# Moving the sum of squares and its dependent steps one output block later in each half pass of the second PEER product

### What does this kernel compute?

```python
def _peer(h, wq, keys1, keys2, u_tab, v_tab):
    ...
        e = ...                                  # 128 expert numbers per token
        g = jax.nn.softmax(vals, axis=-1).astype(xb.dtype)
        a = jax.nn.gelu(jnp.einsum('nd,nhkd->nhk', xb, u_tab[e]))
        return jnp.einsum('nhk,nhkd->nd', g * a, v_tab[e])
```

### What was edited?

TensorE issues the total of the squares after block 3 instead of block 2. On VectorE the scales follow `add_up` 2 and a second `add_row` instead of standing ahead of them, and each pair of splits stands one `add_up` later; the number of operations stays as it was.

```diff
                     add_up(i, gp, 0)
                     add_up(i, gp, 1)
                     add_row(next(rows))
+                    add_up(i, gp, 2)
+                    add_row(next(rows))
                     second.scales(dve, j, ngp)
-                    add_up(i, gp, 2)
+                    add_up(i, gp, 3)
                     second.split_v(dve, j, ngp, 0)
                     second.split_v(dve, j, ngp, 1)
-                    add_up(i, gp, 3)
+                    add_up(i, gp, 4)
                     second.split_v(dve, j, ngp, 2)
                     second.split_v(dve, j, ngp, 3)
-                    add_up(i, gp, 4)
+                    add_up(i, gp, 5)
                     second.split_a(dve, j, ngp, 0)
                     second.split_a(dve, j, ngp, 1)
-                    add_up(i, gp, 5)
+                    add_up(i, gp, 6)
                     second.split_a(dve, j, ngp, 2)
                     second.split_a(dve, j, ngp, 3)
-                    add_row(next(rows))
-                    add_up(i, gp, 6)
                     add_row(next(rows))
                     add_up(i, gp, 7)
                     for k in rows:
...
                         last.then_inc(s(f"y_mm{gp}"), 1)
-                        if r == 2 and ngp is not None:
+                        if r == 3 and ngp is not None:
                             second.total(pe, j, ngp)
```

### Where does the old version spend its time?

One profiled execution on the slowest core, in us unless ns is written; L12 is line 12 of the kernel. 1 busy time (PEld: TensorE's weight loads), 2 busy tenths in 40 slices (PEclk: granted clock), 3 DMA queues, 4 the chain that ended last, 5 costly groups with the idle time before them and its releaser, 6 DMA issues. The chain is left out here.

```text
span 2384.1 us, 33549 instructions
## 1 busy us (share of the span) xinstructions
PE 2198.1 (92%) x11984; PEld 1193.9 (50%) x11984; DVE 1818.4 (76%) x3809; ACT 1257.5 (53%) x1695; POOL 431.1 (18%) x395
## 2 busy tenths in 40 slices
PE   6799998898788897999999999999999999999997
PEld 3466666443455565444555554544444444444443
DVE  2576543545576664788999999973899999999999
ACT  1466572324566762553444445766655566555653
POOL 0011110000011120022323232430122222222220
PEclk9799999898798898999999999999999999999999
DMA  9565562000565664477899999897778777887771
GB/s 392 230 210 174 188 222 81 18 18 9 205 214 190 237 231 183 161 231 249 270 349 306 349 304 351 308 352 284 294 289 312 287 294 293 310 300 291 295 285 71
DMA packets 192074, 574.29 MB, mean 241 GB/s; under 512 B 18464, under 2 KB 52032, under 8 KB 184256
## 3 DMA queue, kind: packets, MB, share of 16 engines
q1 hardware_dynamic: 113872, 329.69, 40.1%
q0 software_dynamic: 47104, 167.80, 18.9%
q10 hardware_dynamic: 30960, 75.07, 8.1%
HBM read 455.48 MB, written 117.00 MB: 240 GB/s over the span
## 5 line engine op out<-in xcount | busy, mean ns | idle before, releaser
L297 PE MATMUL u_ps<-h_hi,lin_hi 128*128 128x512 f16 x1024 | 390.4, 381 | 8.9 <-PEq L74 8.9
L297 PE MATMUL u_ps<-h_lo,lin_hi 128*128 128x512 f16 x1024 | 390.2, 381 | 0.0
L297 PE MATMUL u_ps<-h_hi,lin_lo 128*128 128x512 f16 x1024 | 390.1, 381 | 0.0
L279 DVE SCALAR_TENSOR_TENSOR lin_lo<-lin_raw,lin_wsc,lin_hi 128x1024 f16<-128x1024 f32 x132 | 169.4, 1284 | 166.5 <-ACT lin_hi L273 165.7
L1886 POOL DMA_INDIRECT row<-v_dram,picked x128 | 179.1, 1400 | 575.5 <-DVE acc L2517 448.5
L1950 POOL DMA_INDIRECT row<-u_rows_dram,picked x128 | 176.0, 1375 | 527.3 <-DVE dot_junk L2131 354.0
L273 ACT ACTIVATE lin_hi<-lin_raw,lin_wsc 128x1024 f16<-128x1024 f32 x132 | 151.1, 1146 | 192.0 <-DVE lin_wsc L138 142.0
L2388 PE MATMUL ps_w<-oh_turned,oh_buf 128*128 128x128 f16 x1024 | 224.3, 219 | 4.4 <-ACT region L2060 4.3
L2628 PE MATMUL y_ps<-region 128*128 128x512 f16 x512 | 194.0, 379 | 1.4 <-PEq L1890 1.4
L2630 PE MATMUL y_ps<-lin_hi,lin_raw 128*128 128x512 f16 x512 | 194.0, 379 | 0.0
L2630 PE MATMUL y_ps<-region 128*128 128x512 f16 x512 | 194.0, 379 | 0.0
(11 more groups left out here) (397 smaller groups left out, 4448.2 us busy)
## 6 DMA issues: line engine op xcount, KB each, us to landing
lin_raw<-w_all_dram SPq DMA_DIRECT2D x132, 512.0 KB
act_scratch<-activated ACTq DMA_DIRECT2D x128, 256.0 KB
wgt_scratch<-region ACTq DMA_DIRECT2D x64, 512.0 KB, 6.3
region<-v_dram SPq DMA_DIRECT2D x15, 2048.0 KB
oh_buf<-v_dram SPq DMA_DIRECT2D x15, 2048.0 KB
proj<-w_mod_dram SPq DMA_DIRECT2D x16, 1536.0 KB, 13.5
act_buf<-w_all_dram SPq DMA_DIRECT2D x38, 512.0 KB, 4.3
lin_hi<-split_scratch SPq DMA_DIRECT2D x64, 256.0 KB
```

The source lines that it names most:

```text
L279: nc.vector.scalar_tensor_tensor(out=self.lo[b][:], in0=self.raw[b][:], scalar=self.wsc[:, self.col(b)], in1=self.hi[b][:], op0=ALU.mult, ...
L297: last = nc.tensor.matmul(self.ps[b % 2][:, half, 0:ts.stop - ts.start], w_[:, kc, :], x_[:, kc, ts], start=(j == 0 and kc == 0), stop=(j ...
```

### How long did it take before?

| what | before |
|---|---|
| median of three executions | 2389.95 us |
| the profiled execution, its own time | 2385.92 us |
| span of its profile | 2384.1 us |
| TensorE busy, share of the span | 2198.1 us, 92% |
| VectorE busy, share of the span | 1818.4 us, 76% |
| ScalarE busy, share of the span | 1257.5 us, 53% |
| mean granted clock of TensorE | 0.967 |
| stretch of the 30 totals of the second product | 1715.0 to 2335.8 us |

### What happened to the run time?

| what | before | after |
|---|---|---|
| median of four executions | 2390.03 us | 2419.31 us |
| the profiled execution, its own time | 2385.92 us | 2420.71 us |
| span of its profile | 2384.1 us | 2418.9 us |
| stretch of the 30 totals, first to last | 1715.0 to 2335.8 us | 1720.1 to 2371.9 us |
| one half pass: that stretch / 29 | 21.41 us | 22.48 us |

A forecast was written before the change was run, and what follows sets the result against it. The prediction took a loop from TensorE's first four blocks through total, scales and last split to bound each half pass: 22.36 against 21.41 us. At 0.8 to 1.0 us more each, some 27 us, it gave 2417 us, range 2405 to 2427.

The forecast's parts named there:

- What bounded the stage before: Second product, 30 totals: TensorE and VectorE both fill a 21.41 us half pass almost completely; TensorE's 96 matmuls take 20.7 us.
- the vanished wait for ScalarE's squares: TensorE ahead of the total: 20.4 us over 28 waits, which the change takes away by giving the squares a block more.
- The margin: Last split's end to TensorE's need of it: 1.43 us before; one block of 2.59 us makes it a 1.16 us deficit.
- The sum of the loop: Half pass start through total, scales and last split to next first matmul: 10.14, at most 0.78, 11.34, about 0.1; 22.36 us.
- The gain for each half pass: Loop of 22.36 against 21.41 us, 0.78 us partly avoidable: 0.8 to 1.0 us more in each of 29 or 30.
- the row additions ahead of the scales: VectorE's earlier row additions, ahead of the scales, only fill time in which it then waits; no size given.
- The way to the other side: VectorE, not the loop, still sets the period; part of 20.4 us returns: about 2383 us; chance of over 0.2% faster 0.04.

### Why was the prediction right?

The main cause is the move of the total on TensorE. A half pass (one group of experts, 8 output blocks) now has to wait for a loop of dependencies: four output blocks, the total, VectorE's scales, the splits, and only then the next half pass. One turn of that loop measured 22.40 us, where an ordinary half pass had taken 21.10 or 21.30 us. With that move alone, and VectorE's order left as it was, the kernel took 2420.80 us against 2391.17 us before; with the full change 2419.31 us against 2390.03 us.

**What bounded the stage before.** The prediction said that TensorE and VectorE nearly fill a half pass of 21.41 us, and that the longer loop costs more than the vanished wait for ScalarE's squares gives. Both held: the wait is gone from the trace, and the time grew. The wait's size was read too large, though. The 20.4 us are waits of the loading of weights, which overlaps the matmuls. The matmuls on the two sides of the total start 0.36 us apart in the changed kernel; before, they were 0.35 to 2.02 us apart, some 14 us more in all 30 half passes.

**The margin.** The prediction read that the last split ended 1.43 us before TensorE needed it, took one block of 2.59 us from that margin and expected TensorE to wait for the split, by 1.16 us. It waits 1.18 or 1.38 us in nearly every half pass.

**The sum of the loop.** The prediction gave 10.14 us for the first four blocks, at most 0.78 us to the scales, 11.34 us from the scales to the end of the last split, and about 0.1 us to the first matmul: 22.36 us. One turn in the changed kernel measured 10.14 + 0.54 + 11.48 + 0.24 = 22.40 us. Three of the four terms were mis-sized by 0.14 to 0.24 us, and it is luck that their errors cancel. The 0.78 us held part of a wait that no longer exists; the scales' second operation mostly takes 0.31 us in the changed kernel, 0.17 us in the kernel with the total moved alone, for a reason that no run shows; and the border between split and matmul is 0.10 or 0.24 us, by buffer set.

**The gain for each half pass.** The prediction expected 0.8 to 1.0 us more in each. Ordinary half passes, with four rows added, went from 21.10 and 21.30 us to 22.20 and 22.40 us, which is 1.1 us. The sum of the loop was not too small for that. It was set against the mean of 21.41 us, which contains three half passes in which VectorE adds a fifth gathered row (22.52 us each), where the ordinary ones took 21.20 us on average. Over 29 half passes the stretch grew by 31.0 us in the profiled runs, where the prediction had 27 us; the medians differ by 29.3 us.

**Two terms that the sum did not have.** They nearly cancel, which is luck again. Behind two of the half passes with a fifth row TensorE waited 2.03 and 2.08 us for the split, its granted clock fell behind each wait, and the half passes that followed took 23.90 us each, where others of their buffer set took 22.20 us: together 3.4 us lost. On the other side the fifth row itself became cheaper: its half pass took 1.42 us more than an ordinary one of its buffer set before and 0.23, 0.64 and 0.69 us more after, since the row partly fills time in which VectorE otherwise waits for the total: 2.7 us saved in three half passes.

**VectorE's order.** The prediction said that the row additions ahead of the scales only fill time in which VectorE then waits. In the changed kernel that nearly holds: the medians with the total moved alone and with the full change are as good as equal, but ordinary half passes are 0.13 us shorter with VectorE's order left as it was. The order is not free by itself either: with the total put back after block 2 and only VectorE's order changed, the kernel took 2394.25 us, ratio 1.0017 (1.0002 to 1.0033), because an addition that needs block 2 then stands ahead of the scales.

**The way to the other side.** The prediction's rival was that VectorE goes on setting the half pass and the vanished wait brings the time to about 2383 us. That happened once the loop was short enough: with the total after block 3 but two additions of 0.66 us moved behind the splits, the kernel took 2382.98 us, ratio 0.9971 (0.9955 to 0.9988). One block more on the loop, with the total after block 4, gave 2555.60 us in the one execution made.

The Trainium skill, "Perfetto Trace Analysis", section "Optimization Strategy", says that the same gap repeating on the engine that should be saturated can mean too little SBUF or PSUM for the next tile. Here the gap of 1.18 or 1.38 us repeats with the buffers unchanged, and moving two additions in VectorE's order takes it away but for 0.20 us in every other ordinary half pass.

### What carries over to other kernels?

When one pass prepares the operands of the next, add up the loop before moving a step: the work up to the step, its latency, everything that the engines do in program order up to the last operand, and the start of the next pass. A step may be late if the sum stays under what the busiest engine needs; here 22.4 us against the 21.2 us of an ordinary half pass before was too much, and moving unrelated operations of 1.3 us from the inside of the loop to behind it made the kernel with the same late total faster than the kernel before (2382.98 against 2391.17 us). A short wait that the move removes is no measure of the gain when the other engine has no slack: of 20.4 us read in the trace, the stretch gave back 4.7 us even with the loop shortened.

### What did the runs show of the hardware?

A wait of TensorE can cost more than its length. In the changed kernel's timeline of TensorE, the matmuls run on at full rate for about 1 us behind a wait of 2.03 us and then at half rate:

```profile
2065.40 0.38 PE L2630 MATMUL y_ps<-region 128*128 128x512 f16 x1
2067.80 0.39 PE L2628 MATMUL y_ps<-lin_hi,lin_raw 128*128 128x512 f16 x1 [2.03 <-DVE lin_raw L490]
...
2069.19 0.63 PE L2628 MATMUL y_ps<-lin_hi,lin_raw 128*128 128x512 f16 x1
2069.61 0.63 PE L2629 MATMUL y_ps<-lin_lo,lin_raw 128*128 128x512 f16 x1
...
2072.52 0.38 PE L2630 MATMUL y_ps<-lin_hi,lin_raw 128*128 128x512 f16 x1
```

The start times are 0.42 to 0.43 us apart there, against 0.2157 us elsewhere: TensorE's lower level, 1.2 instead of 2.4 GHz. The granted clock is 0.90 and then 0.76 in the two slices of 5 us from 2065 us, the first number behind the busy times:

```profile
2065.00:2070.00 5.00, 2.97 (x12) 1.05 (x11) 5.00 (x7) 2.17 (x2) 0.94 (x1) 0.90 0.94 383
2070.00:2075.00 5.00, 5.00 (x19) 2.05 (x18) 3.70 (x7) 1.84 (x2) 2.95 (x1) 0.76 0.98 342
```

Behind the waits of 1.0 to 1.6 us ahead of the other half passes of this kernel no such stretch followed. A wait of 2.03 or 2.08 us was, but one of 2.14 us in the kernel with the total moved alone was not:

```profile
1894.63 0.39 PE L2628 MATMUL y_ps<-lin_hi,lin_raw 128*128 128x512 f16 x1 [2.14 <-DVE lin_raw L490]
...
1904.79 0.38 PE L2630 MATMUL y_ps<-lin_hi,lin_raw 128*128 128x512 f16 x1
```

These 48 matmuls start 10.16 us apart from first to last, the full rate. Ahead of the whole product TensorE waits 0.61 and 1.41 us around one small matmul, in code that the change leaves alone. In the profile of the changed kernel the clock fell behind these waits, in that of the kernel before it did not:

```profile
1685.00:1690.00 5.00, 4.44 (x14) 1.70 (x15) 3.67 (x4) 4.66 (x6) 0.00 (x0) 0.67 0.63 224
```

```profile
1685.00:1690.00 5.00, 5.00 (x25) 2.28 (x24) 4.22 (x4) 5.00 (x7) 0.00 (x0) 1.00 0.70 249
```

The first line is from the changed kernel, the second from the kernel before; the half pass that begins there took 24.19 and 22.50 us. So the length of the wait does not decide alone, and what else does was not tried. With the total after block 4, TensorE waits 3.6 to 3.8 us ahead of each half pass; behind one wait of 3.82 us the matmuls ran at half rate at once, and 12 of them took 5.09 us instead of 2.59 us.

The Trainium skill, "TensorE: Matmul & The Clock Gate", section "Wait — 56ns, not 53.3ns?", gives 215.7 ns from start to start for 512 columns at 2.4 GHz and 426.7 ns at 1.2 GHz. The traces agree with both: 0.2157 us, and 0.42 to 0.43 us.
